# Gathering the tokens of an expert as whole rows of 4 KB, with eight transposes a run

### What does this kernel compute?

```python
def moe_ffn(h, w_router, b_router, w_up, b_up, w_down, b_down):
    t = h.reshape(N, D)                                  # N = 512, D = 1024
    top_logit, top_e = lax.top_k(t @ w_router + b_router, TOP_K)   # TOP_K = 4
    gate = jax.nn.softmax(top_logit, axis=-1).reshape(A)
    ...
    # for each expert e, over the rows xb of the tokens that chose it:
    u = xb @ w_up[e] + b_up[e]                           # 1024 -> 2048
    glu = jnp.minimum(u[:, :D_FF], SWIGLU_LIMIT)
    lin = jnp.clip(u[:, D_FF:], -SWIGLU_LIMIT, SWIGLU_LIMIT)
    act = glu * jax.nn.sigmoid(SWIGLU_ALPHA * glu) * (lin + 1.0)
    y = act @ w_down[e] + b_down[e]                      # 1024 -> 1024
    ...
    # every token sums its 4 results, each times its gate
```

### Which lines change?

Each run gathers whole rows of 4 KB with one transfer, into 64 partitions (narrow) or 96 (wide) of one tile `xg`. The transposes of a run become eight of 64 or 96 rows in place of four of 128 (and, for wide runs, four of 64 more). The transposed rows stand in one tile `xT`, of which ScalarE writes the first half of the rows' columns and VectorE the second, in every run; the order of tokens over partitions follows (`slot_no`). The scatter of the results stays in half rows.

```diff
@@ -297,19 +297,18 @@
...
         at[0] = 0
-        xgA, xgB = carve(HD), carve(HD)
+        xg = carve(D)
         pick0 = carve(NB * W, "p (b n) -> p b n", b=NB)
...
         sel_down = carve(WIDE // 2).bitcast(BF16)
-        idxA_next, idxB_next = carve(1).bitcast(U32), carve(1).bitcast(U32)
+        idx_next = carve(1).bitcast(U32)
         idxA_cur, idxB_cur = carve(1).bitcast(U32), carve(1).bitcast(U32)
...
         gateA_tab, gateB_tab = carve(RUNS), carve(RUNS)
-        xTA = carve(KT * WIDE, "p (i h g n) -> p i h g n", i=KT // 2, g=2, h=2)
-        xTB = carve(KT * NARROW, "p (i h n) -> p i h n", i=KT // 2, h=2)
+        xT = carve(KT * W, "p (k n) -> p k n", k=KT)
         hTA = carve(KT * WIDE, "p (i g h n) -> p i g h n", i=KT // 2, g=2, h=2)
@@ -643,10 +642,15 @@
...
             g.wait_ge(xn_ready, 2 * NB + 1)
-            for q in range(8):
-                fours = slot_no[:, :, 32 * q:32 * q + 32].rearrange("p j (a b) -> p j a b", b=4)
-                g.iota(fours, pattern=[[W, BLOCKS], [1 if q < 4 else -1, 8], [8, 4]], base=NARROW * (q % 2) if q < 4 else WIDE + 7,
+            for h in range(2):
+                fours = slot_no[:, :, 64 * h:64 * h + 64].rearrange("p j (a b) -> p j a b", b=4)
+                g.iota(fours, pattern=[[W, BLOCKS], [1, 16], [16, 4]], base=0,
                        channel_multiplier=0, allow_small_or_imprecise_dtypes=True).then_inc(iota_ready, 1)
+            for q in range(4):
+                fours = slot_no[:, :, P + 32 * q:P + 32 * q + 32].rearrange("p j (a b) -> p j a b", b=4)
+                for c in range(2):
+                    g.iota(fours[:, :, :, 2 * c:2 * c + 2], pattern=[[W, BLOCKS], [1, 8], [16, 2]], base=WIDE + 8 * c,
+                           channel_multiplier=0, allow_small_or_imprecise_dtypes=True).then_inc(iota_ready, 1)
             made(g.iota(tie[:, :], pattern=[[-1, NE]], base=NE - 1, channel_multiplier=0, allow_small_or_imprecise_dtypes=True))
@@ -659,10 +663,9 @@
...
                    allow_small_or_imprecise_dtypes=True).then_inc(sort_consts, 1)
-            g.wait_ge(iota_ready, 8)
-            g.memset(xgA, 0.0).then_inc(xg_zero, 1)
-            g.memset(xgB, 0.0).then_inc(xg_zero, 1)
-            g.wait_ge(xg_zero, 2)
+            g.wait_ge(iota_ready, 10)
+            g.memset(xg, 0.0).then_inc(xg_zero, 1)
+            g.wait_ge(xg_zero, 1)
             for b in range(NB):
@@ -673,13 +676,10 @@
...
                 g.sem_inc(gathers, 1)
-                g.indirect_dma_start(out=xgA[:, :], out_offset=None, in_=h_rows,
-                                     in_offset=bass.IndirectOffsetOnAxis(ap=idxA_next[:, :], axis=0),
-                                     bounds_check=2 * T - 1, oob_is_err=False).then_inc(xg_in, 16)
-                if r.wide:
-                    g.indirect_dma_start(out=xgB[0:2 * NARROW, :], out_offset=None, in_=h_rows,
-                                         in_offset=bass.IndirectOffsetOnAxis(ap=idxB_next[0:2 * NARROW, :], axis=0),
-                                         bounds_check=2 * T - 1, oob_is_err=False).then_inc(xg_inB, 16)
+                n = W if r.wide else WIDE
+                g.indirect_dma_start(out=xg[0:n, :], out_offset=None, in_=h_full,
+                                     in_offset=bass.IndirectOffsetOnAxis(ap=idx_next[0:n, :], axis=0),
+                                     bounds_check=T - 1, oob_is_err=False).then_inc(xg_in, 16)
 
@@ -795,13 +795,10 @@
...
                 pe.wait_ge(xg_in, r.times(16))
-                if r.wide:
-                    pe.wait_ge(xg_inB, r.wides(16, -16))
-                for i in range(KT // 2):
-                    t = pe.transpose(bank[5][:, P * i:P * i + P], xgA[:, P * i:P * i + P], ident[:, :])
-                if r.wide:
-                    for i in range(KT // 2):
-                        t = pe.transpose(bank[6][:, 64 * i:64 * i + 64], xgB[0:64, P * i:P * i + P], ident[0:64, 0:64])
+                n = W if r.wide else WIDE
+                for k in range(KT):
+                    c0 = W * (k % 4)
+                    t = pe.transpose(bank[5 + k // 4][:, c0:c0 + n], xg[0:n, P * k:P * k + P], ident[0:n, 0:n])
                 t.then_inc(xgT_done, 1)
@@ -828,15 +825,14 @@
...
                 pe.wait_ge(xTA_ready, r.times(1, 1))
-                if r.wide:
-                    pe.wait_ge(xTB_ready, r.wides())
+                pe.wait_ge(xTB_ready, r.times(1, 1))
 
...
                     for g in range(3 if r.wide else 2):
-                        lhsT = xTA[:, k % 4, k // 4, g, :] if g < 2 else xTB[:, k % 4, k // 4, :]
+                        lhsT = xT[:, k, 32 * g:32 * g + 32]
                         for t in range(4):
@@ -858,7 +854,7 @@
...
                             expert_chunk_in(pe, q, o + k)
-                        lhsT = xTA[:, k, 0, g, :] if g < 2 else xTB[:, k, 0, :]
+                        lhsT = xT[:, k, 32 * g:32 * g + 32]
                         for t in range(4):
@@ -1207,9 +1203,7 @@
...
                     a.wait_ge(xgT_done, 1)
-                    x3 = bank[3][:, 0:4 * W].rearrange("p (i n) -> p i n", i=4)
-                    a.activation(xTA[:, :, 0, :, :], x3[:, :, 0:WIDE].rearrange("p i (g n) -> p i g n", g=2), ACT.Copy)
-                    a.activation(xTB[:, :, 0, :], x3[:, :, WIDE:W], ACT.Copy).then_inc(xTA_ready, 1)
+                    a.activation(xT[:, 0:4, :].rearrange("p k n -> p (k n)"), bank[3][:, 0:4 * W], ACT.Copy).then_inc(xTA_ready, 1)
                 elif kind == "nT" and s[1] == "ffn":
@@ -1329,7 +1323,8 @@
...
                 a.wait_ge(xgT_done, r.times(1, 1))
-                a.activation(xTA.rearrange("p i h g n -> p (i h g n)"), bank[5][:, :], ACT.Copy).then_inc(xTA_ready, 1)
+                n = W if r.wide else WIDE
+                a.activation(xT[:, 0:4, 0:n], bank[5][:, 0:4 * W].rearrange("p (k n) -> p k n", k=4)[:, :, 0:n], ACT.Copy).then_inc(xTA_ready, 1)
 
@@ -1672,7 +1667,7 @@
...
                     if b == 0:
-                        v.wait_ge(iota_ready, 8)
+                        v.wait_ge(iota_ready, 10)
                         v.wait_ge(sel_up_used, 1)
@@ -1680,9 +1675,7 @@
...
                     v.wait_ge(xgT_done, 1)
-                    x4 = bank[4][:, 0:4 * W].rearrange("p (i n) -> p i n", i=4)
-                    v.tensor_copy(xTA[:, :, 1, :, :], x4[:, :, 0:WIDE].rearrange("p i (g n) -> p i g n", g=2))
-                    v.tensor_copy(xTB[:, :, 1, :], x4[:, :, WIDE:W]).then_inc(xTB_ready, 1)
+                    v.tensor_copy(xT[:, 4:8, :].rearrange("p k n -> p (k n)"), bank[4][:, 0:4 * W]).then_inc(xTB_ready, 1)
                 elif kind == "onehot0":
@@ -1722,13 +1715,13 @@
...
                     v.tensor_scalar(idxB_tab[:, col], idxB_f, 2.0, rowB_c, ALU.mult, ALU.add)
-                    v.tensor_scalar(idxB_next, idxB_f, 2.0, rowB_c, ALU.mult, ALU.add)
-                v.tensor_scalar(idxA_next, idxA_f, 2.0, rowA_c, ALU.mult, ALU.add).then_inc(idx_ready, 1)
+                    v.tensor_scalar(idx_next[WIDE:W, :], idxB_f[WIDE:W, :], OOB, None, ALU.add)
+                v.tensor_scalar(idx_next[0:WIDE, :], idxA_f[0:WIDE, :], OOB, None, ALU.add).then_inc(idx_ready, 1)
 
...
                 v.wait_ge(xgT_done, r.times(1, 1))
-                if r.wide:
-                    v.tensor_copy(xTB.rearrange("p i h n -> p (i h n)"), bank[6][:, 0:256]).then_inc(xTB_ready, 1)
+                n = W if r.wide else WIDE
+                v.tensor_copy(xT[:, 4:8, 0:n], bank[6][:, 0:4 * W].rearrange("p (k n) -> p k n", k=4)[:, :, 0:n]).then_inc(xTB_ready, 1)
 
```

### Where does the old version spend its time?

The page is one execution under the profiler, slowest core; times in us unless marked ns, Lnnn a source line. Parts: engine busy times, 40 slices in busy tenths (PEclk is TensorE's granted clock), DMA queues, the critical chain, the costliest instruction groups (busy, mean ns, idle before and its releaser), DMA issues.

```text
span 1586.2 us, 28480 instructions
## 1 busy us (share of the span) xinstructions
PE 1499.0 (95%) x11025; PEld 633.9 (40%) x11025; DVE 518.9 (33%) x1360; ACT 247.7 (16%) x556; POOL 183.3 (12%) x192
## 2 busy tenths in 40 slices
PE   7999899999999799999999999999999999999993
PEld 3444466554544434334433242242433433333331
DVE  3224334340224455242224232242323322242232
ACT  3113333311221111011001110011100100011012
POOL 1000000070002011201211102011020111101101
PEclk9999999999999899999999999999999999999997
DMA  6211032043002999999999999999999999999994
GB/s 242 93 67 54 1 123 91 1 140 119 26 28 80 378 401 394 402 411 414 406 401 410 409 415 409 402 413 411 416 406 413 413 413 414 405 416 410 413 395 163
DMA packets 87743, 468.47 MB, mean 295 GB/s; under 512 B 12500, under 2 KB 12600, under 8 KB 38384
## 3 DMA queue, kind: packets, MB, share of 16 engines
q1 hardware_dynamic: 76056, 443.73, 68.6%
q0 software_dynamic: 11504, 23.08, 5.6%
q10 hardware_dynamic: 72, 0.02, 0.0%
HBM read 454.73 MB, written 17.43 MB: 298 GB/s over the span
## 4 chain that ended last, share of the span: by engine, by line
PE 64%; DMA 30%; DVE 3%; issue 1%; ACT 1%; POOL 0%; SPq 0%; DVEq 0%; POOLq 0%; ACTq 0%
DMA arena<-in_w_up 26%; PE bank L782 24%; PE bank L841 13%; PE bank L863 8%; PE bank L896 7%; PE bank L906 3%; DMA ring<-in_w_down 2%; DMA arena<-h_rows,arena 1%; PE bank L1060 1%; PE bank L1043 1%; PE bank L854 1%; PE bank L1086 1%; PE bank L930 1%; PE bank L801 1%; PE bank L813 1%
## 5 line engine op out<-in xcount | busy, mean ns | idle before, releaser
L841 PE MATMUL bank<-ring,arena 128*32 128x512 f32 x2768 | 305.4, 593 | 5.9 <-DMA ring<-in_w_up 5.8
L782 PE MATMUL bank<-ring,actT 128*128 128x512 f32 x448 | 199.7, 601 | 0.1
L863 PE MATMUL bank<-arena 128*32 128x512 f32 x1312 | 162.3, 594 | 18.9 <-DMA arena<-in_w_up 18.9
L841 PEld LDWEIGHTS bank<-ring,arena 128*32 128x32 f32 x2768 | 88.7, 110 | 214.3 <-issue 197.7
L1755 DVE TENSOR_SCALAR tokA<-bank 64x512 f32<-64x512 f32 x64 | 43.7, 683 | 385.2 <-PE bank L841 377.9
L841 PE MATMUL bank<-actT,arena 128*32 128x512 f32 x1312 | 147.2, 594 | 0.0
L676 POOL DMA_INDIRECT arena<-h_rows,arena x31 | 33.2, 1070 | 832.2 <-DVE arena L1726 776.5
L896 PE MATMUL bank<-arena 128*32 128x512 f32 x1024 | 126.0, 593 | 2.2 <-DMA arena<-in_w_down 2.2
L782 PEld LDWEIGHTS bank<-ring,actT 128*128 128x128 f32 x448 | 84.8, 193 | 99.5 <-issue 98.7
L896 PE MATMUL bank<-ring,arena 128*32 128x512 f32 x992 | 122.3, 593 | 2.2 <-DMA ring<-in_w_down 2.0
L1337 ACT ACTIVATE tokA<-tokA 128x512 f32<-128x512 f32 x32 | 20.2, 630 | 489.5 <-DVE tokA L1755 489.5
(11 more groups left out here) (347 smaller groups left out, 1437.3 us busy)
## 6 DMA issues: line engine op xcount, KB each, us to landing
ring<-in_w_up SPq DMA_DIRECT2D x130, 1024.0 KB, 25.6
arena<-in_w_up SPq DMA_DIRECT2D x64, 1024.0 KB, 25.4
arena<-in_w_down SPq DMA_DIRECT2D x64, 1024.0 KB, 27.6
actT<-in_w_up SPq DMA_DIRECT2D x62, 1024.0 KB, 25.6
ring<-in_w_down SPq DMA_DIRECT2D x62, 1024.0 KB, 26.6
ring<-in_w_in SPq DMA_DIRECT2D x12, 1024.0 KB, 7.7
ring<-in_w_ck SPq DMA_DIRECT2D x4, 1024.0 KB, 6.4
ring<-in_w_out SPq DMA_DIRECT2D x4, 1024.0 KB, 6.3
```

What stands on the lines that cost most here:

```text
L782: mm = pe.matmul(o, lhsT, rhs, start=(k == 0), stop=(k == KT - 1))
L841: mm = pe.matmul(bank[g][32 * t:32 * t + 32, :], lhsT, w[:, 512 * t:512 * t + 512], start=False, stop=(k == KT - 1))
L863: mm = pe.matmul(bank[g][32 * t:32 * t + 32, :], lhsT, moe_slot[(o + k) % MOE_RING][:, 512 * t:512 * t + 512], start=False, stop=False)
```

### What were the times without the change?

| | |
|---|---|
| time, median of 3 (lowest to highest) | 1585.23 us (1583.58 to 1586.18) |
| the profiled execution's own time / its span | 1588.01 us / 1586.2 us |
| TensorE matmul busy | 1499.0 us, 95% of the span |
| VectorE / ScalarE / GpSimd busy | 518.9 / 247.7 / 183.3 us |
| DMA over the span | 468.47 MB, mean 295 GB/s |
| DMA packets: all / of them under 8 KB / under 512 B | 87743 / 38384 / 12500 |
| chain that ended last | PE 64%, DMA 30%, VectorE 3% |
| TensorE's granted clock, mean | 0.987 |

### What was expected?

The prediction took the DMA engines as the limit, TensorE close behind. Of at most 7.9 us saved on packets it expected some 5 us, as the packet price is generous and TensorE limits wide runs: 1580 us, range 1573 to 1586.5.

### Faster or slower?

The edit cost 1.3% of the run time.

The changed kernel is slower: 1607.82 us (median of 4, 1606.63 to 1608.38) against 1585.70 us for the kernel before, run beside it on the same chip. The ratio is 1.0132, with a 95% interval of 1.0113 to 1.0152. The execution that was profiled took 1607.41 us, its span is 1605.6 us, 19.4 us more than the span before.

The account below looks back on a forecast made before the run.

Parts of the forecast that it names:

- the DMA engines are the limit of the expert stage: Expert stage: DMA engines nearly full, two large queues taking 94.5% and 6.9% of their time, so gather cost delays weights; TensorE close behind.
- 4096 packets of 2 KB become 2048 of 4 KB: Gather of token rows: same bytes in 2048 fewer packets, saving 7.9 us over 16 engines at most, some 5 us expected.
- a packet costs 62 ns as such: DMA queues: fixed price per packet, about 62 ns, from a line through 281 ns at 7.3 KB and 114 ns at 1.7 KB.
- Transposes forecast at 0.98 us in a wide and 0.78 us in a narrow run: TensorE's transposes: wide runs as before, narrow ones 0.78 in place of 0.59 us, adding 2.1 us over eleven runs.
- The way to a slower end: Packet price hidden behind other transfers, TensorE sets the pace, 2.1 us of transposes paid in full: 1588 us; no separate chance given.
- rows would land about a microsecond earlier in a wide run: GpSimd's gather in wide runs: one issue less, rows about a microsecond earlier, taking part of TensorE's 4.7 us wait for rows.

### Why was the prediction wrong?

The change was forecast at 1580 us (1573 to 1586.5), faster; it measured 1607.82 us beside 1585.70, slower by 1.3%. The main cause: the new gather packs its rows into partitions 0 to 63, or 0 to 95, where the old one spread most of them over all 128. While it moves (from the start of its first packet to the start of its last), the weights' packets of 8 KB take 417 ns in place of 333, and 314 ns at all other times in both kernels; the gather's own packets take 208 in place of 167. By these durations that is 19.5 us of the DMA engines' time, beside 19.4 us of span. When whole rows of 4 KB were gathered over all 128 partitions instead, the packets took 315 and 163 ns and the kernel 1577.13 us, beside 1587.04 us for the kernel before. When the kernel before, with nothing of the change in it, had its 128-partition gather split into two of 64 partitions, the weights' packets took 414 ns and the kernel 1612.68 us. When the changed kernel gathered half rows, in two transfers, into its packed partitions, they took 415 ns and the kernel 1608.82 us: neither the length of the row nor the number of transfers is the cause.

- That the DMA engines are the limit of the expert stage, so that what the gather costs them delays weights: right. TensorE's waits for weights grew by 17.5 us, the span by 19.4. It was the same mechanism that was to bring the gain, with the other sign.
- That 4096 packets of 2 KB become 2048 of 4 KB, worth up to 7.9 us: this step failed first. The forecast took the rows of the program's transfers for the packets on the engines. The trace of the kernel before shows 4096 packets of 2 KB in GpSimd's queue in all, and the kernel after shows just as many, beside 3266 and 3389 of 4 KB: two half rows already went as one packet. The queue fell by 320 packets of 11504, which is what one transfer less in each of 20 wide runs gives at 16 packets a transfer (with 31 transfers more, the changed kernel with half rows had 496 packets more). The page of before would have hinted at it: its 11504 packets with 23.08 MB average 2.0 KB, though many are of a few bytes.
- That a packet costs 62 ns as such, whatever its size: it came from a line through the averages of two queues that differ in more than packet size, one of them carrying the adds. It priced packets that were not removed; no run shows the price itself.
- Missing from the forecast altogether: where the rows land. The diff shows it, 128 partitions become 64 or 96, and the forecast read that line only for bytes and packets. It is a term that the forecast put at nothing and that measured 19.5 us, the 14.7 us more that the weights lose during gathers and 4.8 us in the gathers' own packets.
- Transposes forecast at 0.98 us in a wide and 0.78 us in a narrow run: over-priced. They took 0.81 and 0.63 us, so the 2.1 us charged to TensorE were about 0.4 us in eleven narrow runs, and wide runs got cheaper. The way to a slower end that the forecast named (1588 us, with TensorE setting the pace and these 2.1 us paid in full) thus was not what happened.
- That rows would land about a microsecond earlier in a wide run, with one GpSimd issue less: they did not. From the first issue of a wide run to the landing of its last rows it took 8.65 us before and 8.9 us after (medians of 20); a single transfer rose from 7.3 to 8.8 us. TensorE's wait for rows still fell from 4.7 to 2.9 us, but not by the fewer issues: with whole rows over 128 partitions, also one transfer a run and 8.3 us to landing, that wait was 7.2 us. A likely reason, not shown, is that in the changed kernel TensorE came to its transposes later, held up by weights.

The Trainium skill bears on the main cause, in the page "SBUF — State Buffer", section "Door 1: The DMA port swizzle": it says that partitions 0 to 63 reach only 8 of the 16 ports through which DMA writes SBUF. The traces agree for gathers into 64 partitions, in what happens to the transfer beside them: the weights' packets take 420 to 489 ns beside gathers of 55 to 59 rows into partitions 0 to 63, and 315 ns beside the gather spread evenly over 128. They do not show that the ports are the reason, as the gathers into partitions 0 to 95 go beyond those 64, and beside four of them with 82 to 92 rows the weights' packets took 402 to 436 ns.

Two things stay open. The runs do not separate the number of partitions reached from which engine writes which partition; both changed together. And the whole-row gather over 128 partitions gained 9.9 us on the kernel before by the medians, 7.5 us by the means, and its ten times spread over 10 us. The profiled execution took 1583.65 us, with a span 4.3 us shorter than the one before. Of that the packets during gathers explain some 3.4 us (in the kernel before, where the second transfer of a wide run went to 64 partitions already, they took 363 ns beside a gather of 88 rows and 322 ns beside one of 57, with the second transfer absent). The rest of the gain is not taken apart: four of the ten executions, the profiled one among them, took 1583.45 to 1585.79 us at a mean granted clock of 0.987, and the other six, without a profile, 1575.46 to 1577.90 us at 0.989 to 0.991.

### What carries over to other kernels?

Where a stream of large transfers saturates the DMA engines, ask of every small transfer beside it which partitions it writes, not only how many bytes and packets: some 8 MB of gathered rows cost about 20 us more when packed into 64 or 96 partitions. Spread such rows over all 128 partitions as the big stream does, even if that makes the transposes longer; here eight 128-row transposes in every run, 1.02 us from start to start, came with a faster kernel. And count packets in the trace before pricing their removal: rows of the program need not be packets of the engine.

### What did the runs show of the hardware?

Half rows of 2 KB that a gather writes to different partitions appear two to a packet: in the kernel before, in the same with its gather split in two, and in the changed kernel with half rows, GpSimd's queue had packets of 4096 and a few hundred of 2052 B for them, and no packet of 2048 B beyond the 4096 that the whole-row kernels have too. A change of the row length in the program did not change the packet.

A gather into 64 or 96 partitions hurts others more than itself. In the changed kernel its own packets take 208 ns where they took 167, those of the weights beside it 417 ns where they took 333. There are 2815 of the latter and 1866 of the former, and of the 19.5 us more of engine time the weights' packets carry 14.7 us, three quarters.

A wait of TensorE also costs what follows it. In the changed kernel's timeline two waits for weights stand ahead of a wide run's transposes:

```profile
962.71 1.93 PE L837 MATMUL bank<-ring,arena 128*32 128x512 f32 x16 [1.43 <-DMA ring<-in_w_up]
966.76 2.87 PE L837 MATMUL bank<-ring,arena 128*32 128x512 f32 x16 [2.12 <-DMA ring<-in_w_up]
969.56 1.54 PE L801 MATMUL bank<-ident,arena 96*128 96x96 f32 x8
```

And the windows view of the same kernel, the stretch before and the one with the waits (busy time and count of each engine, then the granted clock, the DMA share and GB/s):

```profile
940.00:960.00 20.00, 20.00 (x196) 9.14 (x192) 8.88 (x26) 2.88 (x5) 2.97 (x3) 1.00 1.01 421
960.00:972.00 12.00, 8.45 (x66) 2.90 (x62) 2.04 (x3) 0.00 (x0) 1.05 (x1) 0.86 1.03 364
```

After the waits the granted clock averages 0.86 over the stretch: from 967.6 to 971.0 us it was at 0.50, the lower of its two levels (1.2 GHz of 2.4), and the same eight transposes took 1.47 us from start to start where they took 0.81 us at 903.86. The same came after waits for weights of 2.33 us before 1066.4 and of 1.42 us before 1315.6, with the clock at 0.50 from 1066.6 and from 1315.7 us on; in the kernel before, whose longest wait for weights there was 1.9 us, it averaged 1.00 from 545 to 1560 us. A gather's packets moved from 960.6 to 964.6 us, within this stretch, and the weights' packets beside them took 398 ns; the packets of two scatters, issued at 957.75 and 959.62 us, fall into it as well. The DMA engines brought 364 GB/s in it against 421 in the stretch before, and how much of that is the gather's part is not taken apart.
